# TensorE's attention and retention heads, written out before, become two loops that run at run time

## Chip, core and metric

One core of one Trainium2 chip. The metric is the device time of one execution in microseconds (us), less is better. Each kernel is run several times and the median counts.

## What is computed

One inference step of one layer of a decoder, for a prompt of 512 positions (`x_prompt`) and 8 single-token samples (`x_sample`), with model width 2048, all in float32. Cut to what matters here:

```python
def layer(h, p, win_caches, ret_state, g_pre, w_in, ...):
    u = rms_norm(h, g_pre)
    z = jnp.einsum('bsd,de->bse', u, w_in)              # 2048 -> 22528 columns
    qa, ka, va, za, qr, kr, vr, zr, ga, gb = jnp.split(z, split_points, axis=-1)
    for g in range(N_GROUPS):                            # 3 dilated windows, 8 heads of 128
        o, l = dilated_band(q_g, k_g, v_g, DILATIONS[g], WINDOWS[g], slopes[g])
        ...
    ya = combine_groups(outs, lses)... * silu(za)
    yr, r_new = retention_chunkwise(qr, kr, vr, ret_state, retention_log_decay())   # 8 heads of 256
    yr = normed(yr) * g_ret * silu(zr)
    merged = sigmoid(ga) * (ya @ w_a_out) + sigmoid(gb) * (yr @ w_r_out)
    h = h + rms_norm(merged @ w_o, g_post)
    h = h + sigmoid(h @ w_ple_gate) * (p @ w_ple_proj)
    return h, new_win, r_new
```

For the samples the attention reads key and value caches of 128, 512 and 2048 rows, and the caches, moved on by one row, are outputs too.

## The kernel before

Every engine has one program of its own, and they are tied together by semaphores alone. Columns of the weights are worked through in units: a unit is 128 columns of `w_in` against all 520 positions (512 of the prompt and 8 samples). SyncE loads 1 MB of weights for it, ScalarE and VectorE split them into a high and a low part (`hi`, `lo`), and TensorE's `unit` multiplies in three passes over 16 tiles of the width and two halves of 260 positions: 3 x 16 x 2 = 96 matmuls at L475, into one of two accumulators. ScalarE takes the result out. The buffers are double, so that TensorE always has weights ready for the next unit.

The stages in order: a start (transposes, norm, a small projection); 8 attention heads of 10 units (q, k and v of three groups, and the gate z); 8 retention heads of 8 units; 8 gate groups of 4 units; three projections and the last, gated one. Between the units' matmuls TensorE does the work of the heads themselves, in fixed places named `hooks`: transposes of k and v (`head_rows`, L542), scores (`scores_far`, `scores_near`), the exchange of maxima and sums, the turn of the probabilities (`prob_turn`), the product with the values (`values`), and for the samples `row_turn`, `sample_values` and `sample_states`. `hooks[6][2]`, say, is done in unit 6 ahead of tile 2. The first attention head and the first two retention heads have other hooks than the rest; the rest are alike.

How the heads are issued differs by engine. SyncE, ScalarE, VectorE and GpSimd already run them as loops at run time (`count.loop`). TensorE's program has heads 1 to 7 of attention and 2 to 7 of retention written out, and uses `count.loop` only from the gate groups on (L754, L763, L770, L775, L797), with bodies of 384 and fewer matmuls.

What a wait waits for is kept by `count`, an object of class `Waits` with a `Tally` for each semaphore. `count.due(s)` gives the value that the next wait on `s` must reach. In written-out code that is a number. In a loop it is an expression in the loop's register `i`:

```python
    def next(self, skip=0):
        self.local += 1 + skip
        n = self.base + self.local
        return self.unit * n if self.i is None else self.unit * (self.i * self.rate + n)
```

`count.loop(n, rates, first)` needs the rate of each semaphore that is waited for in the body, how much it moves on in one pass, and checks it at the end of the body. The loop's own instructions (register, compare and branch) are recorded under L335.

Of the kernel before, what the change touches and what calls it, by code (L numbers as in the profile page):

```python
# [34 lines left out]
H = 8  # L35
# [49 lines left out]
def build(nc, x_prompt, x_sample, cache0, cache1, cache2, state, p_prompt, p_sample, g_pre, w_in, g_ret,  # L85
# [16 lines left out]
    def sem(name):  # L102
        return stack.enter_context(nc.semaphore(name))
# [93 lines left out]
    def sems(name, n):  # L197
        return [sem(f"{name}{i}") for i in range(n)]
# [7 lines left out]
    s_wready = sem("weights_ready")  # L206
    s_unit = sem("unit_done")
    s_accfree = sems("acc_free", 2)
    s_full = sems("aux_full", 4)
    s_free = sems("aux_free", 4)  # L210
    s_xt = sem("xT_ready")
    s_sq = sem("squares_ready")
# [14 lines left out]
    s_zT = sem("head_tile_ready")  # L227
    s_z = sem("silu_z_ready")
    s_knat = sem("k_rows_ready")
    s_vnat = sem("v_rows_ready")  # L230
# [6 lines left out]
    s_stats = sem("max_and_sum_ready")  # L237
    s_gap = sem("max_gaps_ready")
    s_weigh = sem("max_gaps_exponentiated")
    s_prob = sem("probs_ready")  # L240
# [6 lines left out]
    s_ks = sem("scaled_k_ready")  # L247
    s_pt = sem("probs_turned")
    s_vn = sem("ret_v_rows_ready")
    s_sm = sem("decayed_scores_ready")  # L250
# [18 lines left out]
    s_vprod = sem("weighted_v_ready")  # L269
# [8 lines left out]
    s_rnew = sem("sample_state_new")  # L278
# [178 lines left out]
    def _(pe):  # L457
        count = Waits(pe)
# [153 lines left out]
        def attention_head(first):  # L612
            hooks = {
                **({} if first else {0: {8: [row_turn]}}),
                4: {8: [lambda: head_rows(kT[:, 0, :], 3, 3)]},
                5: {8: [lambda: head_rows(kT[:, 1, :], 0, 3)]},
                6: {2: [lambda: head_rows(kT[:, 2, :], 0, 3)], 4: [lambda: scores_far(1)], 6: [lambda: scores_far(2)],
                    8: [lambda: scores_near(0)], 11: [lambda: scores_near(1)]},
                7: {6: [lambda: head_rows(vT[:, 0, :], 0, 3)], 13: [exchange]},
                8: {2: [lambda: head_rows(vT[:, 1, :], 0, 3)]},  # L620
                9: {1: [lambda: prob_turn(0)], 3: [lambda: prob_turn(1)], 5: [lambda: prob_turn(2)],
                    6: [lambda: head_rows(vT[:, 0, :], 0, 3)], 11: [lambda: prob_turn(3)], 15: [values]},
            }
            for j in range(UNITS_ATT):
                if first and j == 0:
                    unit(0, U_KS, tiles_due={k: 1 for k in U_KS})
                else:
                    unit(j % 2, hooks=hooks.get(j))

        attention_head(True)  # L630
        for h in range(1, H):
            attention_head(False)


# [84 lines left out]
        def retention_head(nth):  # L719

            hooks = {
                0: {8: [row_turn]} if nth == 0 else {12: [sample_scores]} if nth == 1 else {},
                2: {2: [sample_probs]} if nth == 1 else {8: [sample_values]} if nth == 2 else {},
                3: {8: [lambda: sample_states(0)]} if nth else {},
                4: {4: [lambda: ret_rows(rk, 0, 2, 0)], 8: [lambda: ret_rows(rk, 1, 0, 1)],
                    **({13: [lambda: sample_states(1)]} if nth else {})},
                5: {1: [lambda: ret_scores(0)], 5: [lambda: ret_scores(1)], 9: [lambda: ret_scores(2)],
                    13: [lambda: ret_scores(3)]},
                6: {2: [lambda: ret_rows(rv, 0, 0, 0)], 6: [lambda: ret_rows(rv, 1, 0, 1)]},
                7: {0: [vrow_turn], 1: [lambda: ret_values(0)], 5: [lambda: ret_values(1)], 9: [ret_state], 13: [ret_norm]},  # L730
            }
            for j in range(UNITS_RET):
                unit(j % 2, hooks=hooks.get(j))

        retention_head(0)
        retention_head(1)
        for h in range(2, H):
            retention_head(2)

        def sample_norm():  # L740
# [1225 lines left out]
```

## Time and profile before

| | |
|---|---|
| median of 3 runs | 3080.41 us (3079.71 to 3083.68) |
| profiled execution, its own time | 3083.68 us |
| its span, first to last instruction | 3082.1 us |
| TensorE matmul busy | 3016.6 us (98%) |
| TensorE weight loads busy | 2968.9 us (96%) |
| VectorE busy | 1128.8 us (37%) |
| ScalarE busy | 827.8 us (27%) |
| granted TensorE clock, mean | 0.989 of full |

PE is TensorE's matmuls, PEld its weight loads, and both come from one instruction stream; PEldq are the instructions that TensorE's sequencer handles itself (register, branch, semaphore). DVE is VectorE, ACT ScalarE, POOL GpSimd, SP SyncE. A row of a timeline has the start in us, the length in us, engine, line, operation, what is written and read, and the count of instructions merged into it; idle time ahead of it stands in brackets. A row of a line has the durations in ns (least, median, greatest) and the first and last start in us. A row of the windows has the stretch, its length, for each engine the busy us and the count of instructions, then the granted clock, the mean share of the 16 DMA engines that was busy, and GB/s. A queue's row has packets, MB and the time of its packets as a share of the 16 engines; q8 and q14 carry instructions, in packets of 16 KB (q8) and 8 KB (q14).

### The profile page before, as it was taken

The numbers are of one execution on the slowest core, as the hardware profiler recorded it, in microseconds if no ns is written. First come the engines' busy times: TensorE is split into PE (matmuls) and PEld (weight loads), VectorE is DVE, ScalarE is ACT, GpSimd is POOL, SyncE is SP. The second block draws the span as 40 slices with busy tenths as digits, with TensorE's granted clock in tenths as the row PEclk, the third lists the DMA queues.
The fourth block names the chain that finished last, engine by engine and source line by source line (L and its number), as shares of the span: only waits on it lengthen the run. The fifth ranks groups of instructions, "written<-read, shape, count | busy, mean of one in ns | idle before, by whom it ended". The sixth has DMA issues, their size and how long they took to land.

```text
span 3082.1 us, 58219 instructions
## 1 busy us (share of the span) xinstructions
PE 3016.6 (98%) x24438; PEld 2968.9 (96%) x24438; DVE 1128.8 (37%) x1325; ACT 827.8 (27%) x1065; POOL 370.7 (12%) x553
## 2 busy tenths in 40 slices
PE   7999999999999999999999999999999999998798
PEld 7999999999999999999999999999999999998798
DVE  5324233242332423354354354342122333423632
ACT  6222232222322222222222222222222221322322
POOL 2000000000000001121122022021001100100410
PEclk8999999999999999999999999999999999999899
DMA  9565646556475644464465465586665566655352
GB/s 312 186 201 193 225 166 224 199 193 230 158 235 191 194 145 138 148 193 139 147 195 154 137 189 164 162 262 233 211 202 183 177 224 210 226 190 161 99 182 76
DMA packets 534965, 574.55 MB, mean 186 GB/s; under 512 B 15561, under 2 KB 495625, under 8 KB 531593
## 3 DMA queue, kind: packets, MB, share of 16 engines
q1 hardware_dynamic: 490944, 428.31, 43.8%
q0 software_dynamic: 43856, 143.69, 14.2%
q8 instruction: 147, 2.41, 0.3%
q14 instruction: 18, 0.14, 0.0%
HBM read 515.67 MB, written 232.42 MB: 243 GB/s over the span
## 4 chain that ended last, share of the span: by engine, by line
PE 95%; DVE 2%; DMA 1%; ACT 1%; DVEq 0%; issue 0%; ACTq 0%; SPq 0%; POOL 0%; POOLq 0%
PE acc L475 85%; PE aux L646 1%; PE aux L656 1%; PE aux L665 1%; PE aux L715 1%; DVE stage_buffers L1666 1%; PE aux L547 1%; DMA stage_buffers<-in_x_prompt 1%; PE aux L603 0%; PE aux L554 0%; PE acc L538 0%; PE aux L639 0%; PE aux L673 0%; PE aux L574 0%; PE aux L706 0%; PE aux L588 0%
## 5 line engine op out<-in xcount | busy, mean ns | idle before, releaser
L475 PE MATMUL acc<-moving,weights 128*128 128x260 f32 x22080 | 2736.7, 285 | 13.0 <-DVE weights L1135 6.8
L475 PEld LDWEIGHTS acc<-moving,weights 128*128 128x128 f32 x22080 | 2680.1, 189 | 25.5 <-issue 14.4
L1135 DVE TENSOR_TENSOR weights<-raw_weights,weights 128x2048 fp32r<-128x2048 f32 (+1 forms) x242 | 538.8, 2226 | 1276.5 <-ACT weights L817 1262.0
L817 ACT ACTIVATE weights<-raw_weights 128x2048 fp32r<-128x2048 f32 (+1 forms) x242 | 451.3, 1865 | 214.3 <-PE acc L475 205.3
L892 ACT ACTIVATE stage_buffers<-acc 128x520 f32<-128x520 f32 x96 | 58.2, 606 | 799.4 <-PE acc L475 799.2
L898 ACT ACTIVATE stage_buffers<-acc 128x260 f32<-128x260 f32 x48 | 30.9, 643 | 395.4 <-PE acc L475 395.4
L1703 POOL DMA_DIRECT2D out<-stage_buffers x72 | 50.1, 696 | 672.4 <-DVEq L1218 506.5
L1024 ACT ACTIVATE stage_buffers<-acc 128x520 f32<-128x520 f32 x32 | 19.4, 606 | 265.6 <-PE acc L475 255.8
L1784 POOL DMA_DIRECT2D out<-stage_buffers x64 | 45.6, 718 | 132.9 <-DVEq L1443 116.0
L1427 DVE SCALAR_TENSOR_TENSOR stage_buffers<-stage_buffers,sampled 128x256 f32<-128x256 f32 x128 | 52.1, 479 | 21.3 <-ACT stage_buffers L971 21.3
L1736 POOL DMA_DIRECT2D stage_buffers<-in_cache_win x24 | 21.8, 908 | 289.8 <-DVE sample_keep L1308 194.1
L1680 DVE TENSOR_TENSOR stage_buffers<-stage_buffers 128x520 f32<-128x520 f32 x16 | 11.2, 700 | 117.3 <-ACTq L1112 117.3
L1703 POOL DMA_DIRECT2D sg_scr<-stage_buffers x32 | 17.4, 545 | 302.4 <-ACTq L1025 263.5
L1875 POOL TENSOR_TENSOR stage_buffers<-stage_buffers 128x520 f32<-128x520 f32 x16 | 27.1, 1698 | 218.8 <-DVE stage_buffers L1666 218.8
L1626 DVE TENSOR_TENSOR stage_buffers<-acc,stage_buffers 128x520 f32<-128x520 f32 x16 | 11.2, 700 | 112.1 <-PE acc L475 112.1
L1651 DVE TENSOR_TENSOR stage_buffers<-stage_buffers 128x520 f32<-128x520 f32 x16 | 11.2, 700 | 110.8 <-ACTq L1089 110.8
L489 PE MATMUL acc<-moving,weights 128*128 128x260 f32 x192 | 28.6, 308 | 18.2 <-DVE moving L1670 18.2
L1773 POOL DMA_DIRECT2D stage_buffers<-in_state_ret x64 | 45.4, 715 | 6.9 <-issue 4.3
L489 PEld LDWEIGHTS acc<-moving,weights 128*128 128x128 f32 x192 | 26.3, 209 | 20.7 <-issue 13.0
L1703 POOL DMA_DIRECT2D vrow_scr<-stage_buffers x8 | 4.1, 515 | 348.5 <-DVEq L1503 348.5
L1703 POOL DMA_DIRECT2D y_scr<-stage_buffers x24 | 13.2, 551 | 266.4 <-DVE stage_buffers L1521 125.7
L1777 POOL DMA_DIRECT2D stage_buffers<-vrow_scr x64 | 45.2, 711 | 0.0
(230 smaller groups left out, 1629.2 us busy)
## 6 DMA issues: line engine op xcount, KB each, us to landing
raw_weights<-in_w_in SPq DMA_DIRECT2D x176, 1024.0 KB, 5.9
out<-in_cache_win SPq DMA_DIRECT2D x128, 1023.5 KB, 8.7
out<-in_cache_win SPq DMA_DIRECT2D x32, 1022.0 KB, 7.9
out<-stage_buffers POOLq DMA_DIRECT2D x120, 256.0 KB, 4.0
stage_buffers<-in_cache_win POOLq DMA_DIRECT2D x48, 512.0 KB, 7.3
stage_buffers<-in_state_ret POOLq DMA_DIRECT2D x64, 256.0 KB, 4.8
raw_weights<-in_w_r_out SPq DMA_DIRECT2D x16, 1024.0 KB, 5.8
raw_weights<-in_w_o SPq DMA_DIRECT2D x16, 1024.0 KB, 5.8
```

Source lines behind the costliest of these rows:

```text
L475: mm = pe.matmul(acc[:, par, half, 0:HC], W[:, par, wp, k, :], U[:, up, k, a:b], start=(k == ks[0] and n == 0), stop=(k == ks[-1] and n == 2))
L489: mm = pe.matmul(acc[:, par, half, 0:HC], W[:, par, wp, k, :], U[:, up, k, a:b], start=(k == 0 and n == 0), stop=(k == KD - 1 and n == 2))
L547: mm = pe.transpose(aux[:, bank, tb * P:(tb + 1) * P], src[:, tb * P:(tb + 1) * P], ident[:])
L817: act.activation(W[:, par, 0, 0:k], raw[:, par, 0:k], ACT.Copy).then_inc(s_whi, 1)
L892: act.activation(halves(dst), acc[:, par, :, 0:HC], func, scale=scale).then_inc(ready, 1)
L898: act.activation(in_residue_order(dst)[:, 0:HC // RES], by_residue(acc[:, par, 0, 0:HC]), ACT.Copy, scale=1.0)
L1135: dve.tensor_tensor(W[:, par, 1, 0:k], raw[:, par, 0:k], W[:, par, 0, 0:k].bitcast(F32), ALU.subtract).then_inc(s_wready, 1)
L1427: dve.scalar_tensor_tensor(out=r_st[:, half, b, j, :], in0=r_v[:, half, b, :], scalar=zs[:, bass.ds(h * 2 * NS + at, 1)], in1=r_st[:, half ...
L1703: pool.dma_start(dst, src).then_inc(stored, 16)
L1773: pool.dma_start(r_st[:, half, b], state[0, half * HB + b, bass.ds(h, 1)].rearrange("o (j p) e -> p (o j) e", p=P)).then_inc(s_rst[half], 16)
L1777: pool.dma_start(r_v[:, half, b].rearrange("p (e c) -> p e c", e=2), v_src[b:b + 1].broadcast_to([P, 2, P])).then_inc(s_rst[half], 16)
L1784: pool.dma_start(ret_s[0, half * HB + b, bass.ds(h, 1)].rearrange("o (j p) e -> p (o j) e", p=P), r_st[:, half, b]).then_inc(s_rnewst[half ...
```

## The change

Both Python loops over the heads in TensorE's program become `count.loop`, with the rates of all semaphores that a head waits for. Nothing else is changed: the body of a head, the order of the matmuls and the programs of the other engines are as before.

```diff
         attention_head(True)
-        for h in range(1, H):
+        with count.loop(H - 1, [(s_wready, 10), (s_accfree[0], 5), (s_accfree[1], 5), (s_zT, 9), (s_free[0], 3),
+                                (s_free[1], 3), (s_free[2], 3), (s_free[3], 8), (s_stats, 1), (s_prob, 1), (s_vnat, 3), (s_pt, 4)],
+                        first=1) as h:
             attention_head(False)
...
         retention_head(0)
         retention_head(1)
-        for h in range(2, H):
+        with count.loop(H - 2, [(s_wready, 8), (s_accfree[0], 4), (s_accfree[1], 4), (s_zT, 6), (s_free[0], 5),
+                        (s_free[1], 6), (s_free[2], 2), (s_free[3], 3), (s_sm, 4), (s_vn, 2), (s_ks, 2),
+                        (s_sq, 2), (s_vprod, 1), (s_rnew, 2)], first=2) as h:
             retention_head(2)
```

## Rows read from the trace of the kernel before

**Rows 1.** The page: busy time, share of the span and instructions of each engine.

```profile
PE 3016.6 (98%) x24438; PEld 2968.9 (96%) x24438; DVE 1128.8 (37%) x1325; ACT 827.8 (27%) x1065; POOL 370.7 (12%) x553
```

**Rows 2.** The page: chain that ended last, by engine and by line.

```profile
PE 95%; DVE 2%; DMA 1%; ACT 1%; DVEq 0%; issue 0%; ACTq 0%; SPq 0%; POOL 0%; POOLq 0%
PE acc L475 85%; PE aux L646 1%; PE aux L656 1%; PE aux L665 1%; PE aux L715 1%; DVE stage_buffers L1666 1%; PE aux L547 1%; DMA stage_buffers<-in_x_prompt 1%; PE aux L603 0%; PE aux L554 0%; PE acc L538 0%; PE aux L639 0%; PE aux L673 0%; PE aux L574 0%; PE aux L706 0%; PE aux L588 0%
```

**Rows 3.** TensorE's waits, the two longest: who waited, for whom, us, times.

```profile
PE acc L489 <- DVE moving L1670: 18.2, 10, 12.7
PE acc L475 <- DVE weights L1135: 6.8, 2, 4.4
```

**Rows 4.** Windows of one attention head and one retention head, TensorE.

```profile
322.82:450.84 128.02, 128.02 (x1067) 1.00 0.61 201
...
1310.01:1423.03 113.02, 113.02 (x887) 1.00 0.54 164
```

**Rows 5.** Line L335, a jump back in the gate loop, 2276 to 2277.

```profile
L335 PEldq ALU_OP  x1: 32/32/32, 2276.5 to 2276.5; - x1
L335 PEldq COMPARE_BRANCH  x1: 208/208/208, 2276.6 to 2276.6; - x1
L335 PEldq FUSED_REGOPS  x1: 44/44/44, 2276.8 to 2276.8; - x1
```

**Rows 6.** Timeline of TensorE, 2079 to 2372.

```profile
2079.56 291.47 PE L475 MATMUL acc<-moving,weights 128*128 128x260 f32 x2424
```

**Rows 7.** Timeline of TensorE, 194.7 to 242.

```profile
194.57 46.38 PE L475 MATMUL acc<-moving,weights 128*128 128x260 f32 x384
```

**Rows 8.** Line L466, 568 to 573.

```profile
L466 PEldq EVENT_SEMAPHORE  x1: 51/51/51, 570.8 to 570.8; - x1
```

**Rows 9.** Timeline of TensorE, 568 to 580.

```profile
572.00 6.74 PE L475 MATMUL acc<-moving,weights 128*128 128x260 f32 x54
```

**Rows 10.** Line L466, 1420 to 1425.

```profile
L466 PEldq EVENT_SEMAPHORE  x1: 51/51/51, 1422.9 to 1422.9; - x1
```

**Rows 11.** Timeline of TensorE, 1418 to 1440.

```profile
1422.47 17.74 PE L475 MATMUL acc<-moving,weights 128*128 128x260 f32 x143
```

**Rows 12.** DMA queues, seven attention heads, 188.7 to 1084.8: packets, MB, share.

```profile
q8 instruction: 58, 0.95, 0.4%
```

**Rows 13.** DMA queues, six retention heads, 1308.5 to 1986.6.

```profile
q8 instruction: 42, 0.69, 0.4%
```

**Rows 14.** DMA queues, gate loop, first pass, 2094 to 2140.1.

```profile
q8 instruction: 3, 0.05, 0.5%
```

**Rows 15.** DMA queues, gate loop, other five passes, 2140.1 to 2370.8, all queues.

```profile
q1 hardware_dynamic: 39921, 39.38, 52.4%
q0 software_dynamic: 1600, 5.33, 6.0%
q14 instruction: 1, 0.01, 0.0%
```

**Rows 16.** DMA issues of the run: count, KB each, median us to landing.

```profile
row_scr<-mean_d POOLq DMA_DIRECT2D x8, 36.0 KB, 1.8
...
vrow_scr<-stage_buffers POOLq DMA_DIRECT2D x8, 8.0 KB, 5.0
```

**Rows 17.** Windows at the end of an attention and of a retention head.

```profile
570.80:573.50 2.70, 2.70 (x25) 2.70 (x25) 0.00 (x0) 0.49 (x1) 0.00 (x0) 1.00 0.01 3
1422.50:1425.10 2.60, 2.60 (x21) 2.36 (x20) 0.00 (x0) 1.87 (x2) 0.00 (x0) 1.00 0.01 3
```

**Rows 18.** Timeline, 515 to 517.5: a copy of ScalarE and a weight load.

```profile
515.62 0.67 ACT L899 ACTIVATE stage_buffers<-acc 128x252 f32<-128x252 f32 x1
...
516.34 0.44 PEld L547 LDWEIGHTS aux<-ident,stage_buffers 128*128 128x128 f32 x4
```

**Rows 19.** Line L472, 2373 to 2374.

```profile
L472 PEldq EVENT_SEMAPHORE  x1: 51/51/51, 2373.3 to 2373.3; - x1
```

**Rows 20.** Timeline of weight loads, 2366 to 2376.

```profile
2373.40 2.86 PEld L475 LDWEIGHTS acc<-moving,weights 128*128 128x128 f32 x17 [2.58 <-issue]
```

## The prediction

> **What bounds the kernel now.** I read the page first: TensorE is busy 98% of the span, as matmul and as weight load, and no other engine reaches 40% [rows 1]. The chain that ended last says the same: 95% of it is TensorE, 85% the matmuls of L475 [rows 2]. The list of TensorE's waits is short: the two longest sums are 18.2 us, ahead of the last stage (L489), and 6.8 us in two waits [rows 3]. The windows then show how regular those stretches are: each attention head takes 128.0 us and each retention head 113.0, with TensorE busy in all of it and the granted clock full [rows 4]. So there is no slack on this engine. Anything that keeps TensorE from its next instruction comes out at the end one for one, and no other engine's gain can matter.
>
> **The change part by part.** It touches TensorE's program alone. Attention heads 1 to 7 and retention heads 2 to 7, written out before, become two loops that run at run time, of 7 and 6 passes. The matmuls, their order, the semaphores and the other engines stay. Three things differ.
>
> *1. The branches.* A pass ends with an add, a taken COMPARE_BRANCH of 208 ns, and the next pass's first register operation 0.2 us after the branch began [rows 5]. The kernel has such loops already. In the gate stage 2424 matmuls, of which 2304 are in the loop of six passes, run in 291.47 us, 120.2 ns each [rows 6]. Straight-line code takes 46.38 us for 384, 120.8 ns each with the last one's tail [rows 7]. Five taken branches thus cost nothing visible. What hides them is the sequencer's lead: it handles the semaphore wait of the next head's first unit at 570.8 [rows 8], while that unit's matmuls start near 572.7 (6 matmuls of 0.12 us after 572.00) [rows 9]. That is a lead of about 2.0 us. In retention it takes the same wait at 1422.9 [rows 10], and 18 matmuls of the old unit that start at 1422.47 run until 1424.7 or later [rows 11]: 1.8 us or a little more. I use 2.0 for both. Branches alone: 11 x 0 = 0. If that cover were gone: 11 x 0.2 = 2.3 us.
>
> *2. Where the code comes from.* The instruction queue q8 brings TensorE's code in pieces of 16 KB. It brings 58 in the seven attention heads, 8.3 a head, about 136 KB [rows 12]. It brings 42 in six retention heads, 7.0 a head, 115 KB [rows 13]. In the first pass of the gate loop it brings 3 [rows 14], and in the other five passes none: the queues listed there are q1, q0 and another engine's q14 [rows 15]. So a body of three pieces, and the one behind it, stays on the engine, and a jump back finds it. The new bodies are over twice as long, and longer still by the register operations. No row shows what happens when a jump goes back 8 pieces or 7.
>
> If the target is no longer there, the sequencer stands until it has been fetched. The price of a fetch: the packets took 0.4% of 16 engines in 896 us, 57 us over 58 pieces, 1.0 us each [rows 12]. That is the lower bound, and with it the lead covers all. To it comes what every transfer has between issue and landing; the small store of 36 KB (row_scr) shows 1.8 us in all, so about 1.7 beside its own data. That gives 1.0 + 1.7 = 2.7 us. The upper bound is the 5.0 us of the 8 KB store to vrow_scr [rows 16]. I take 2.7, since at both places where the jump will stand the queues are quiet: the DMA share is 0.01 from 570.8 to 573.5, and 0.01 from 1422.5 to 1425.1 [rows 17], so nothing stands ahead of the fetch.
>
> Exposed per jump: 0.2 for the branch + 2.7 - 2.0 of lead = 0.9 us. Attention jumps back 6 times: 5.4 us. Retention jumps back 5 times: 4.5 us. Bounds: 0 at a fetch of 1.0; at 5.0 it is 3.2 us x 11 = 35 us. The later pieces of a pass cost nothing, as they don't today: a piece lasts 128.0 / 8.3 = 15 us, and is fetched while the one ahead runs.
>
> The Trainium skill (Runtime: NRT & Kernel Launch, section Instruction fetch mechanics) says that TensorE's instruction memory is a FIFO of 128 KiB filled in blocks of 16 KiB, and that a taken branch to a block outside the window must wait for a fetch. By this rule 8.3 pieces are too many and the attention jumps miss, as I have it, which gives the 5.4 us; retention's 7 and a bit stand at the edge. The same section says that the memory is only two such lines; the five passes without a fetch speak against it, since their body alone has three.
>
> *3. Waits against registers.* In a loop the value of a wait must be computed: one ALU_OP of 32 ns for most [rows 5]. A head has 47 waits in attention. An estimate from the code: some 35 more short instructions per head, beside 2 x 1067 matmuls and weight loads [rows 4], all handled in the lead, so cost 0. If the lead were gone, 7 x 35 x 0.03 = 8 us in attention and as much again in retention. One effect remains. Some waits, now on the matmul itself, may move onto the register operation ahead of it, and so stop the sequencer rather than the engine. That matters only where the semaphore comes just in time. ACT's copy ends at 516.29 and the weight load of L547 that waits for it starts at 516.34 [rows 18]; the third piece of keys in unit 6 is this place, the second piece of values in unit 8 and the turn of the sampled rows in the next unit 0 look the same. After a late wait of the sequencer's own, taken at 2373.3, the weight load starts at 2373.40 [rows 19, 20], so about 0.1 us is lost in place of nearly none. Between 0 and 3 places x 7 heads x 0.1 = 2.1 us; I take half, 1.0 us. Behind the waiting instruction stands everything of TensorE; ACT and DVE shift with it, and nothing else waits longer.
>
> **Sum.** 5.4 + 4.5 + 1.0 = 10.9 us. The profiled execution took 3083.68 us around a span of 3082.1; it is the slowest of the three and 3.3 us above their median. Against itself it would come to 3094.6; against the median of 3080.41 to 3091.3, and that is what I give.
>
> **Rivals.**
> *A. Nothing is exposed (not slower).* The place is the jump back, the mechanism the 2.0 us lead: if all 8.3 pieces stay on the engine, or if a fetch lasts under 1.8 us, the 11 jumps cost 0 and only the 1.0 us of late waits is left: 3081.4. For it: the gate loop costs nothing, and the small store lands in 1.8. Against it: bodies two and a half times longer than any loop that is shown to stay.
> *B. Attention fetches, retention stays.* 5.4 + 1.0 = 6.4 us: 3086.8. It turns on whether retention's 7 pieces and the next stay where attention's 8.3 don't. The Trainium skill's 128 KiB (same page and section) would give this too if retention's body just fits.
> *C. A jump costs more than one fetch.* If the target lies at the end of a piece, the next one is needed at once: a second 2.7 us, uncovered, at each of the 6 jumps of attention, 16.2 more: 3107.5. A second fetch that overlaps the first adds only its 1.0 us: 6 more, 3097.3. If a fetch lasts as long as the upper bound, 3080.4 + 35 + 1 = 3116.
> *D. The change gains.* Fewer pieces fetched, so less DMA beside the loads. They are 0.4% of the engines' time [rows 12], and TensorE waits for no load in these heads, so 0: it would be no faster.
>
> **How the numbers follow.** Forecast (all 11 jumps, one partly hidden fetch each; own range 3086 to 3097): 0.38. A: 0.27. B: 0.15. C: 0.17. D or another gain: 0.03. The range takes in A and most of C: 3081 to 3104. About 0.2%, 6 us, is what a measurement of this kernel can tell from no change. Slower by more: the forecast nearly whole, half of B and C, 0.37 + 0.08 + 0.17 = 0.62. Within: A, the other half of B and what is left, 0.35. Faster: 0.03.
>
> **What the profile after would show.** With the fetches: q8 still brings some 8 pieces in each attention pass; the branch at L335 of each pass is followed by a gap in the sequencer's records of 2 to 3 us, and by idle time of TensorE ahead of the first L475 of the head, named issue, of 0.9 us, 11 times; attention heads of 128.9 us, retention heads of 113.9 where they were 113.0. Step 2 is wrong if q8 is silent after the first pass of a loop, or if it brings pieces and TensorE shows no idle time. Step 3 shows in the start of L547 against the end of ACT L899, and wrong in heads longer than the gap at the jump explains. An idle time of 2 us or more at attention's jumps and not at retention's is C. I would be wrong altogether if a wait of DVE or ACT for TensorE, or one of SP for its loads, showed up on the chain inside these heads.

## The result

| | before | after |
|---|---|---|
| median | 3080.39 us (4 runs, 3079.71 to 3083.68) | 3132.48 us (4 runs, 3132.25 to 3133.17) |
| profiled execution, its own time | 3083.68 us | 3126.95 us |
| its span | 3082.1 us | 3125.4 us |

The ratio of the medians is 1.0168 (95% interval 1.015 to 1.0185): the kernel became 52 us slower. 3091.3 had been forecast, and the range ended at 3104. The profiled execution of the changed kernel is not among its four runs, and is 5.5 us faster than their median.

In the page of the changed kernel only TensorE is busier than it was, and by little: PE has 3026.9 us where it had 3016.6, and PEld 2975.1 where it had 2968.9 [rows 1]. The other engines have the same to 1 us, and the chain is TensorE's as before [rows 2]. New is the idle time ahead of L475 that no other engine ends. The first rows are the page's lines on busy time, the chain and that group (last columns: idle time before it, and the part that ended as "issue").

```profile
PE 3026.9 (97%) x24438; PEld 2975.1 (95%) x24438; DVE 1128.4 (36%) x1325; ACT 827.4 (26%) x1065; POOL 369.7 (12%) x553
...
PE 94%; DVE 2%; issue 1%; ACT 1%; DMA 1%; DVEq 0%; ACTq 0%; SPq 0%; POOL 0%; POOLq 0%
...
L475 PE MATMUL acc<-moving,weights 128*128 128x260 f32 x22080 | 2748.1, 285 | 45.2 <-issue 32.7
```

The waits of TensorE from the first attention jump to the first retention jump hold two lines (us in total, times, longest). The second lies in the written-out retention heads and was there before at the same 2.7. The first is twelve idle times for six jumps.

```profile
PE acc L475 <- issue: 23.2, 12, 2.4
PE aux L689 <- DVEq L1466: 2.7, 1, 2.7
```

The same view of the retention loop has five idle times for five jumps.

```profile
PE acc L475 <- issue: 8.2, 5, 1.9
```

The instruction queue brings 11 pieces in the first attention pass and 9 in the first retention pass (packets, MB, share):

```profile
q8 instruction: 11, 0.18, 0.5%
...
q8 instruction: 9, 0.15, 0.5%
```

What the sequencer does there is in the lines of L335. First the attention loop's first jump, then retention's first, then a jump of the gate loop, which is as it was in [rows 5]. (L335, engine, operation: durations in ns, first and last start.)

```profile
L335 PEldq COMPARE_BRANCH  x1: 3352/3352/3352, 314.4 to 314.4; - x1
L335 PEldq FUSED_REGOPS  x1: 50/50/50, 317.8 to 317.8; - x1
```

```profile
L335 PEldq COMPARE_BRANCH  x1: 3717/3717/3717, 1459.1 to 1459.1; - x1
```

```profile
L335 PEldq COMPARE_BRANCH  x1: 208/208/208, 2275.3 to 2275.3; - x1
```

A branch that stays within loaded code is recorded with 208 ns. One that has to fetch is recorded with the whole fetch: all eleven of the new loops have 3330 to 3823 ns. TensorE's timeline at the same two jumps:

```profile
315.82 0.64 PE L475 MATMUL acc<-moving,weights 128*128 128x260 f32 x4
317.97 0.86 PE L475 MATMUL acc<-moving,weights 128*128 128x260 f32 x5 [1.50 <-issue]
320.77 6.92 PE L475 MATMUL acc<-moving,weights 128*128 128x260 f32 x43 [1.94 <-issue]
```

```profile
1458.56 2.71 PE L475 MATMUL acc<-moving,weights 128*128 128x260 f32 x18
1463.06 7.21 PE L475 MATMUL acc<-moving,weights 128*128 128x260 f32 x58 [1.79 <-issue]
```

At each of the six attention jumps there are two pauses: 1.49 to 1.90 us, five matmuls, and 1.94 to 2.39 us. Retention has one, of 1.44 to 1.89 us.

A third loss is seen only in the granted clock. The windows of 1 us at the first jump show it (stretch, its length, PE busy and matmuls, granted clock, DMA share, GB/s).

```profile
320.00:321.00 1.00, 0.23 (x2) 1.00 0.00 0
321.00:322.00 1.00, 1.00 (x10) 0.96 0.09 16
322.00:323.00 1.00, 1.00 (x6) 0.50 0.25 77
...
324.00:325.00 1.00, 1.00 (x6) 0.50 0.97 289
325.00:326.00 1.00, 1.00 (x9) 0.84 1.08 314
```

After the second pause TensorE runs at 0.50 of its clock, 1.2 GHz in place of 2.4, for some 3 us: matmuls then start 0.217 us apart and not 0.120. This comes after each of the six double pauses, for 11 to 25 matmuls, 104 in all, and after one of the five pauses of retention, for 16. By those rows it is 120 x 0.097 = 11.6 us. These matmuls count as busy, which is why PE has more of it.

The heads as windows (PE busy and matmuls, clock): the first attention pass, the fourth, the first retention pass and the third. Before, they took 128.02 and 113.02 us [rows 4].

```profile
314.36:447.91 133.55, 130.11 (x1067) 0.99 0.59 193
715.62:850.78 135.16, 131.04 (x1067) 0.97 0.59 191
1459.08:1574.13 115.05, 113.26 (x887) 1.00 0.53 161
1688.93:1805.60 116.67, 114.78 (x887) 0.99 0.53 159
```

The two profiled executions can be lined up matmul by matmul, 24438 in each. The seven attention heads of the loop cost 37.7 us more than they did (5.5 to 7.4 a jump), and the six of retention 10.9 (1.7 to 2.0 at four jumps, 3.65 at the third, where the clock fell too). That is 48.6 us for the two loops. All the rest of the program is 5.3 us shorter, mostly since before lost clock after waits near 2016 and 2374 (granted clock 0.72 in 6 us each) and this execution did not: 48.6 - 5.3 = 43.3 = 3126.95 - 3083.68. These drops elsewhere come and go from one execution to the next. The medians differ by 52.1, and the 3.5 us from 48.6 to there stay open: no timed run shows its places, only that its mean granted clock is 0.985 to 0.986 where the profiled execution had 0.987.

What the 48.6 us consist of: first pauses at attention 10.2, at retention 8.2, second pauses 13.1, the clock 11.6, late waits 0.7 (below), together 43.8. Each pause also costs more than its idle time, since the first two matmuls behind it start late: by the line-up 1.76 and 2.20 us for the first two pauses of 1.50 and 1.94, and 0.26 us more than the idle time at fourteen of the seventeen, 0.43 at three. That is 5.0 us in all, and with it the 48.6 are accounted for to 0.2 us.

### The profile page after: what moved, and what is told of

Its sections match the earlier page's. It is cut to its first block, busy times and chain, and to the rows that moved or that the text cites. A ratio compares the mean times of both kernels' runs of the same rounds, so it can differ in the third digit from the quotient of the medians.

```text
span 3125.4 us, 58547 instructions
## 1 busy us (share of the span) xinstructions
PE 3026.9 (97%) x24438; PEld 2975.1 (95%) x24438; DVE 1128.4 (36%) x1325; ACT 827.4 (26%) x1065; POOL 369.7 (12%) x553
## 4 chain that ended last, share of the span: by engine, by line
PE 94%; DVE 2%; issue 1%; ACT 1%; DMA 1%; DVEq 0%; ACTq 0%; SPq 0%; POOL 0%; POOLq 0%
PE acc L475 84%; PE aux L648 1%; PE aux L658 1%; PE aux L667 1%; PE aux L717 1%; DVE stage_buffers L1670 1%; PE aux L547 1%; PE aux L603 0%; PE aux L554 0%; PE aux L641 0%; PE aux L675 0%; PE aux L708 0%; PE acc L538 0%; PE aux L574 0%; PE aux L588 0%
## 5 line engine op out<-in xcount | busy, mean ns | idle before, releaser
L475 PE MATMUL acc<-moving,weights 128*128 128x260 f32 x22080 | 2748.1, 285 | 45.2 <-issue 32.7
L475 PEld LDWEIGHTS acc<-moving,weights 128*128 128x128 f32 x22080 | 2687.6, 189 | 61.7 <-issue 49.3
L1431 DVE SCALAR_TENSOR_TENSOR stage_buffers<-stage_buffers,sampled 128x256 f32<-128x256 f32 x128 | 52.1, 479 | 13.7 <-ACT stage_buffers L975 13.6
```

What stands on the lines that cost most here:

```text
L475: mm = pe.matmul(acc[:, par, half, 0:HC], W[:, par, wp, k, :], U[:, up, k, a:b], start=(k == ks[0] and n == 0), stop=(k == ks[-1] and n == 2))
L1431: dve.scalar_tensor_tensor(out=r_st[:, half, b, j, :], in0=r_v[:, half, b, :], scalar=zs[:, bass.ds(h * 2 * NS + at, 1)], in1=r_st[:, half ...
```

## The experiments

**One loop at a time.** What each loop costs by itself, and whether the two costs add.

```diff
         attention_head(True)
-        for h in range(1, H):
+        with count.loop(H - 1, [...], first=1) as h:
             attention_head(False)
 # retention_head stays written out
```

> Only the attention loop stays; the retention heads are written out as before. Fetch theory: the six jumps back of attention carry two pauses each and a stretch at the lower clock, 5.6 to 7.2 us a jump in the changed kernel's profile, so 35 to 42 us over the kernel before (3115 to 3122). Rival, late register waits: the cost is spread over all heads by the number of waits (47 against 43 a head), so attention would have about 55% of the 52 us, 28 us, and heads with no pause at the jump.

Measured: 3117.65 us (3116.81 to 3119.14) against 3080.71 for before, ratio 1.0124 (1.0108 to 1.0141): 36.9 us. Every attention jump has its two pauses again.

```diff
         retention_head(1)
-        for h in range(2, H):
+        with count.loop(H - 2, [...], first=2) as h:
             retention_head(2)
 # attention_head stays written out
```

> Only the retention loop stays. Fetch theory: five jumps with one pause of 1.4 to 1.9 us each, 2.0 us a head with what follows, so 8 to 12 us over before (3088 to 3092). It and the run with attention's loop alone should add up to the 52 us. Rival, late register waits: about 24 us.

Measured: 3091.45 us (3088.81 to 3093.31), ratio 1.0035 (1.0023 to 1.0048): 10.7 us. Each of the five jumps has one pause, 1.42 to 1.70 us. The two costs sum to 47.6 of the 52.1, near the 48.6 of the line-up. So rival B (retention's code stays) is out, and an attention jump costs 6.2 us where a retention jump costs 2.1. A cost by the number of register waits, spread over the heads, is out too: it would have given retention alone some 24 us, and the last attention head of the changed kernel, which ends without a jump back, is 0.07 us longer than it was.

**Why attention pauses twice.** The second pause comes after the same five matmuls at all six jumps. A piece of 16 KB is taken as 256 instructions (an estimate: in the trace of before, the 15029 records of TensorE's stream in the seven heads over the 58 pieces of [rows 12] give 259), and in the compiled program the attention loop's target stands 12 instructions ahead of the end of such a piece. The trace agrees: between the end of the branch and the second pause it has 12 records, two register operations, five weight loads and five matmuls. If rival C's mechanism is the cause, 28 short instructions ahead of the loop, which push the target over the end, must remove six pauses and leave eleven. They are waits that were met long ago, two lines of the source to one instruction of the program.

```diff
         attention_head(True)
+        for _ in range(56):          # 28 instructions in the program
+            pe.wait_ge(s_ident, 16)
         with count.loop(H - 1, [...], first=1) as h:
```

> Both loops, and 28 more short instructions (waits on a semaphore that was reached long ago) ahead of the attention loop, so that the target of its jump moves from 12 instructions ahead of a 16 KB block's end into the start of the next block. Theory that the second pause is the fetch of the next block: it vanishes, the first stays at 1.5 to 1.9 us, and with it goes most of the stretch at the lower clock: 2.0 to 2.5 us a jump in place of 5.6 to 7.2, so 20 to 30 us less than the changed kernel, 3103 to 3112. Rival (the second pause belongs to the length of the body, 8.5 blocks, or to a register wait in unit 0): it stays, 3132.

Measured: 3104.83 us (3102.35 to 3107.44), ratio 1.0079 (1.0062 to 1.0095): 24.1 us above before and 27.7 below the changed kernel. The timeline at the first jump, now with one pause:

```profile
318.21 0.97 PE L475 MATMUL acc<-moving,weights 128*128 128x260 f32 x6
321.10 6.02 PE L475 MATMUL acc<-moving,weights 128*128 128x260 f32 x48 [1.92 <-issue]
```

And the windows behind the first and the second jump, of the changed kernel and then of this one:

```profile
320.00:330.00 10.00, 9.23 (x64) 0.83 0.68 237
...
453.00:463.00 10.00, 8.26 (x56) 0.83 0.67 238
```

```profile
320.00:330.00 10.00, 8.90 (x74) 1.00 0.68 227
...
453.00:463.00 10.00, 10.00 (x85) 1.00 0.69 235
```

Both losses go together: the second pauses (13.1 us) and the lower clock, which follows one jump of eleven here (15 matmuls near 712). By the line-up the seven attention heads cost 13.9 us over before, where they cost 37.7. The added instructions cost a pause of 1.2 us once, as they aren't wholly hidden in the lead.

**Fewer jumps.** Two attention heads a pass leave two jumps, with retention written out. If the cost is per jump, a third of the first experiment's should remain; if the loss came from the code fetched in a pass or from the waits on registers, nearly all of it.

```diff
-        with count.loop(H - 1, [(s_wready, 10), ...], first=1) as h:
+        with count.loop((H - 1) // 2, [(s_wready, 20), ...], first=1) as h:
             attention_head(False)
+            attention_head(False)
+        attention_head(False)
```

> Retention written out; attention in a loop of three passes of two heads and the last head behind it: two jumps back in place of six, with the target where the changed kernel has it. The number of waits against registers is nearly the same (six heads of seven). Fetch theory: cost goes with the jumps, 2 x (5.6 to 7.2) = 11 to 15 us, 3092 to 3095. Rival, waits against registers or the memory of code in general: six sevenths of what the attention loop alone costs stays, 30 us or more.

Measured: 3095.12 us (3093.62 to 3096.48), ratio 1.0051 (1.0034 to 1.0067): 14.4 us. At its two jumps the pauses are 1.57 and 2.40, and 1.59 and 2.03 us, and there are no others in the attention heads. A third of the first experiment's 36.9 would be 12.3, which lies within this run's interval (10.5 to 20.6 us); nearly all of the 36.9 would lie far outside. The cost is one of jumps; that the pass is twice as long doesn't show.

**What the lead is worth.** The pause should be the fetch less what TensorE still has in hand when the branch is reached. That lead is a count of instructions (some 35 by the records), so slow matmuls among them make it longer. The turn of the sums, four matmuls in 1.88 us, was moved from tile 13 to 15 of the last unit. Retention alone is a loop here.

```diff
-                7: {0: [vrow_turn], ..., 9: [ret_state], 13: [ret_norm]},
+                7: {0: [vrow_turn], ..., 9: [ret_state], 15: [ret_norm]},
```

> Retention loop only, with ret_norm (four slow matmuls of 0.44 us) moved from tile 13 to tile 15 of unit 7 in all retention heads, so that it lies among the 35 instructions which the sequencer is ahead at the jump. Theory that the pause is the time of a fetch less the sequencer's lead in time: the lead grows by some 1 us, the pause falls from 1.4-1.9 to 0.4-0.9 us, and the cost over the kernel before from 8-12 us to 3-6. Rival, the pause is a fixed stop of the engine after a jump: it stays at 1.4-1.9.

Measured: 3086.93 us (3085.56 to 3088.77) against 3080.37 for before, ratio 1.0022 (1.0012 to 1.0032). That is 6.6 us, where the retention loop alone cost 10.7. The same jump in that kernel and in this one, timeline and branch:

```profile
1421.58 1.88 PE L673 MATMUL aux<-stage_buffers,mean_rk 128*128 128x512 f32 x4
1422.90 2.71 PE L475 MATMUL acc<-moving,weights 128*128 128x260 f32 x18
1427.07 7.19 PE L475 MATMUL acc<-moving,weights 128*128 128x260 f32 x58 [1.46 <-issue]
```

```profile
L335 PEldq COMPARE_BRANCH  x1: 3390/3390/3390, 1423.4 to 1423.4; - x1
```

```profile
1423.61 1.88 PE L673 MATMUL aux<-stage_buffers,mean_rk 128*128 128x512 f32 x4
1424.92 1.27 PE L475 MATMUL acc<-moving,weights 128*128 128x260 f32 x6
1426.89 7.33 PE L475 MATMUL acc<-moving,weights 128*128 128x260 f32 x59 [0.70 <-issue]
```

```profile
L335 PEldq COMPARE_BRANCH  x1: 3865/3865/3865, 1422.8 to 1422.8; - x1
```

The fetch is no shorter (here the branch is even 0.5 us longer) and the pause is half: TensorE stops 2.2 us after the branch began in the one, 3.4 us in the other. The five pauses are 0.70, 0.63, 0.59, 0.17 and 0.21 us. The move costs 1.4 us once elsewhere, since a wait at L687 grew from 2.7 to 4.1.

**How much code stays.** Before has a gate loop with a body of 3.0 pieces and no fetch. With two gate groups a pass the body has 6.1 pieces, with three 9.1 (both counted in the compiled program, as retention's 7.1 and attention's 8.5; the traces have 1554, 1812 and 2173 records of TensorE's stream in a pass with two gate groups, a retention head and an attention head). All else is as in before.

```diff
-        with count.loop(H - 2, [(s_wready, 4), ...], first=2) as i:
+        with count.loop(3, [(s_wready, 8), ...], first=1) as i:
             gates({})
+            gates({})
```

> The kernel before, with two gate groups in each pass of the gate loop: body 1554 instructions, 6.1 blocks of 16 KB, two jumps back. If at least 8 blocks stay (body, part of one more, and the next one fetched ahead): no fetch after the first pass, branch 208 ns, same time as before. If fewer stay: each of the two jumps takes 3.4 us in the branch and pauses TensorE by about 1.4 us, 3 us in all.

Measured: 3081.1 us (3079.17 to 3084.73) against 3080.37, ratio 1.0007 (0.9998 to 1.0017): no difference. The lines of L335 and the queues from the first jump to the end of the loop:

```profile
L335 PEldq COMPARE_BRANCH  x2: 213/224/235, 2180.4 to 2272.7; - x2
```

```profile
q1 hardware_dynamic: 32269, 32.34, 53.4%
q0 software_dynamic: 1280, 4.26, 6.0%
q14 instruction: 1, 0.01, 0.0%
```

There is no q8: 6.1 pieces stay.

```diff
-        with count.loop(H - 2, [(s_wready, 4), ...], first=2) as i:
+        with count.loop(2, [(s_wready, 12), ...], first=1) as i:
             gates({})
+            gates({})
+            gates({})
```

> The kernel before, with three gate groups in each pass: body 2330 instructions, 9.1 blocks, one jump back. Theory: the one jump misses, branch 3.3 to 3.8 us, pause about 1.4 us, 1.5 us in all over before, hard to tell by time and plain in the trace. Rival (only the retention and attention bodies' own waits make the pause): branch 208 ns.

Measured: 3088.2 us (3085.82 to 3090.51), ratio 1.0027 (1.0016 to 1.0038): 7.8 us for a single jump, far above what had been expected. The branch, TensorE's timeline and the windows around it:

```profile
L335 PEldq COMPARE_BRANCH  x1: 5950/5950/5950, 2228.1 to 2228.1; - x1
```

```profile
2225.81 4.49 PE L475 MATMUL acc<-moving,weights 128*128 128x260 f32 x36
2234.33 5.87 PE L475 MATMUL acc<-moving,weights 128*128 128x260 f32 x34 [4.02 <-issue]
```

```profile
2226.00:2228.00 2.00, 2.00 (x19) 1.00 1.09 320
2228.00:2230.00 2.00, 2.00 (x19) 1.00 1.82 658
2230.00:2232.00 2.00, 0.31 (x3) 1.00 0.04 8
...
2234.00:2236.00 2.00, 1.67 (x9) 0.68 0.04 8
```

That 9.1 pieces don't stay was expected. The price had been taken from jumps where the queues are quiet, as in [rows 17]. Here the branch begins amid loads (DMA share 1.09, then 1.82; a packet counts where it starts, so a share can pass 1), and the packet with the code is seen 3.4 us after the branch began, where it was 1.0 us at the attention jumps. So the branch lasts 5.95 us and not 3.3 to 3.8. That the loads hold the packet back is argued from this one jump, not shown. Some 16 matmuls at the lower clock follow: 4.0 + 1.6 = 5.6 us, and the gate loop costs 5.8 by the line-up with before. The other 2 us of the 7.8 stay open.

**All remedies at once.** Target moved (as in the third experiment), two attention heads a pass, three retention heads a pass, and the late turn of the sums: three jumps remain of eleven.

```diff
+        for _ in range(56):
+            pe.wait_ge(s_ident, 16)
+        with count.loop((H - 1) // 2, [(s_wready, 20), ...], first=1) as h:   # 2 heads a pass
...
+        with count.loop((H - 2) // 3, [(s_wready, 24), ...], first=1) as h:   # 3 heads a pass
...
-                ..., 9: [ret_state], 13: [ret_norm]},
+                ..., 9: [ret_state], 15: [ret_norm]},
```

> Loops with what the runs so far point to: two attention heads a pass (2 jumps) with the target at the start of a block, three retention heads a pass (1 jump), and ret_norm two tiles later. Fetch theory: 2 x 1.7 us in attention, about 0.5 us in retention, 1.4 us for the late norm in retention head 1, so 5 to 6 us over before: 3085 to 3087, with 45% less code. Rival (long bodies or many waits against registers cost by themselves): above 3092.

Measured: 3100.42 us (3097.6 to 3105.13) against 3080.51, ratio 1.0063 (1.0047 to 1.008). That is 13 us above the expected range and in the range of its rival, a cost of long bodies or of register waits. The sum of pieces that each worked alone does not hold, but the trace doesn't show the rival's spread either: the heads between the attention jumps are within 0.1 us of before. TensorE's waits from 314 to 2100:

```profile
PE acc L475 <- issue: 4.9, 3, 2.4
PE aux L693 <- DVEq L1472: 4.1, 1, 4.1
PE aux L721 <- DVEq L1453: 3.3, 1, 3.3
```

The retention jump pauses 0.17 us, as hoped. The two attention jumps pause 2.39 and 2.32 us, since their branches take 4231 and 4169 ns, and 14 to 15 matmuls at the lower clock follow each. The wait at L721 (for VectorE, near 1821) is new, with 30 matmuls at the lower clock behind it, 10 of L721 itself and 20 of L475. By the line-up with before, attention's heads cost 8.6 us, the added instructions 1.5, L693 1.4 and retention's heads 7.2, together 18.7 of the 19.9 us; all but 0.4 of retention's is that new wait and what follows it. Why VectorE is late can be followed back in the trace. Its products start 7.3 us later than the line-up gives, for they wait for ScalarE's L981, which waits for GpSimd's load from `vrow_scr`:

```profile
1812.68 2.01 ACT L981 ACTIVATE stage_buffers<-stage_buffers,small 128x2048 f32<-128x2048 f32 x1 [10.72 <-DMA stage_buffers<-vrow_scr]
```

GpSimd issues these loads 4.1 us later than it did. Of this 1.4 us is there from its first store to `y_scr` on, which waits for the late turn of the sums, and 2.7 us come with the second store, behind which GpSimd goes on after 6.1 us where it did after 3.5. Then the loads themselves take 3.2 us longer. So the late turn has a part in it, through another engine; why the store and the loads took longer stays open.

**Where the target stands in a piece.** The attention branches of the last kernel took 4.2 us where 3.3 to 3.9 had been seen. Either the place of the target within its piece matters, or another fetch was under way. Here both loops are as in the change, but 34 waits ahead of each unit but the first of the first head put the targets 115 and some 90 instructions ahead of a piece's end.

```diff
+                    for _ in range(34 if first else 0):
+                        pe.wait_ge(s_ident, 16)
                     unit(j % 2, hooks=hooks.get(j))
```

> The changed kernel with short waits spread over the first attention head, so that both targets lie inside a block, attention's about 115 and retention's about 90 instructions ahead of the block's end. Theory that the next block is asked for as soon as the first has come: 115 instructions are 7 us of matmuls, longer than a fetch, so one pause of 1.5 to 1.9 us a jump and a time as with the target at the block's start, about 3105. Rival (after a jump each block is asked for only when it is reached): a second pause some 55 matmuls behind the first, and a time as the changed kernel's, 3132.

Measured: 3111.89 us (3105.7 to 3113.6), ratio 1.0093 (1.0077 to 1.011). All jumps have one pause: of the three places tried for the attention target, only the one just ahead of a piece's end gives a second. The time is 7 us above the 3105 that had been expected. By the line-up the two long jumps cost 4.2 and 4.5 us and the other attention jumps 1.8 to 2.3, and a lower clock behind the last retention jump costs 1.6 more. Branches are 3312 to 3856 ns at nine jumps and 4213 and 4498 ns at two. The second jump is one of these: its branch, the timeline, and q8's row from 445 to 448 (packets, MB, share).

```profile
L335 PEldq COMPARE_BRANCH  x1: 4213/4213/4213, 446.1 to 446.1; - x1
```

```profile
450.57 5.63 PE L475 MATMUL acc<-moving,weights 128*128 128x260 f32 x32 [2.37 <-issue]
```

```profile
q8 instruction: 2, 0.03, 6.3%
```

Two packets stand there and not one: the piece behind the loop's end, asked for in the ordinary way, is under way when the branch asks for its own. At both long jumps, and at both attention jumps of the kernel with all remedies, there is such a packet that starts within 0.3 us of the branch's start. Where it starts 0.6 to 1.0 us ahead (the other four attention jumps here) or there is none near, the branch is short. The place of the target doesn't decide it: all six attention jumps here share one, and the third experiment has the same place as the kernel with all remedies, with branches of 3.3 to 3.8 us. That the two hinder one another is argued from this, not shown: no kernel took the packet away and left all else.

## Why the prediction was wrong

It had the direction and, in step 2 and rival C, the mechanisms. It made step 2's loss too small, took the second fetch for unlikely, and left one loss out.

*Step 1, the branches.* Right. A branch that stays in loaded code still costs nothing, 208 ns in the gate loop and 213 to 235 with 6.1 pieces.

*Step 2, that the jumps miss.* Right for both loops: q8 brings 11 pieces in an attention pass and 9 in a retention pass, and all eleven branches stand still for more than 3.3 us. The limit lies between 6.1 and 7.1 pieces. The Trainium skill (Runtime: NRT & Kernel Launch, section Instruction fetch mechanics) gives TensorE 128 KiB in blocks of 16 KiB. The trace agrees: 6.1 pieces and the next one are within 8, 7.1 and the next one are not. Its "only 2 cache lines" is contradicted once more, by the loop of 6.1.

*Step 2, the price.* This term failed first. 0.2 + 2.7 = 2.9 us was forecast for a branch with its fetch; it is 3.3 to 3.8. The term was built from a store's landing time [rows 16]. At the first jump the packet is seen 1.0 us after the branch began, takes 0.9 us, and 1.5 us pass until the sequencer's next instruction; over the eleven the packet takes 0.9 to 1.4 us and the last part 1.4 to 1.6. The lead was about right: 2.1 us in attention and 2.2 in retention against 2.0. The difference is small in the fetch, but the pause is what is left over, so 0.4 to 0.9 us more in the branch, and some 0.1 us until the first matmul, double it: 10.2 + 8.2 = 18.4 us in place of 5.4 + 4.5 = 9.9.

*Rival C.* This is what happened at attention, and it had been given 0.17 and not the likeliest place. The second fetch is almost uncovered: 13.1 us in six places, 16.2 forecast. The place of the target in its piece can be counted before anything runs, once the loop is compiled, and moving it by 28 instructions took 27.7 us off. The prediction left it to chance. Its test, "2 us or more at attention's jumps and not at retention's", holds when the two pauses of a jump are added.

*What no step had.* The granted clock. Two pauses with five matmuls between them leave TensorE at 1.2 GHz for 11 to 25 matmuls: 10.1 us in attention, more than the whole of step 2 was thought to cost. The trace of before had the sign of it: behind the wait of [rows 20] the granted clock is 0.72 over 6 us, with 15 matmuls at 1.2 GHz. The prediction treated idle time as if its price were its length.

*Step 3.* Right in kind and small. At the third piece of keys ScalarE's copy ends at 526.59 + 0.67 = 527.26 and the weight load starts 0.12 us later, where it was 0.05 [rows 18].

```profile
526.59 0.67 ACT L903 ACTIVATE stage_buffers<-acc 128x252 f32<-128x252 f32 x1
...
527.38 0.42 PEld L547 LDWEIGHTS aux<-ident,stage_buffers 128*128 128x128 f32 x4
```

Two such places a head lose about 0.05 us each, which is 0.7 us over seven heads, 1.0 forecast; by the line-up the first head without its jump is 0.07 us longer, the second 0.12. The rest of each head runs matmul by matmul as before, so the short register operations cost nothing.

So 10.9 us had been summed where the loops cost 48.6: 8.5 more in step 2's price, 13.1 in second fetches, 11.6 in the clock, and the rest in what a pause costs beyond its idle time. The upper end of the range stopped below rival C, and no case had C together with the clock.

## What to carry to other kernels

A loop at run time on the engine that bounds the kernel costs nothing while its body stays loaded (6.1 pieces of 16 KB here), and 1.6 to 2.3 us a jump once it doesn't, with quiet queues and at full clock. Count the body in pieces and look where the target falls in its piece before pricing anything: a target just ahead of the end costs a second fetch, which nothing hides (1.6 to 2.4 us here). If such a loop is wanted, make few jumps, put slow instructions just ahead of the branch where no other engine waits for them, look at what the queues do at the jump, and price a pause on TensorE with the clock that it may lose after it.

## What the runs showed of the hardware

- COMPARE_BRANCH on TensorE's sequencer is recorded with the wait for its code: 208 to 235 ns when loaded, 3.3 to 3.9 us with quiet queues, 4.2 to 4.5 us with another piece of code under way, 5.95 us at the one jump amid loads.
- The pause of the engine is that less a lead of some 35 instructions, so it depends on what these are: 1.4 to 1.9 us behind fast matmuls in retention, 0.2 to 0.7 us with four slow ones among them.
- The granted clock went to 0.50 at all fourteen double pauses of the changed kernel, attention alone and two heads a pass (1.4 to 2.0 us and 1.6 to 2.4 us, with five matmuls between), at one of them already between the two. It did so after all five single pauses of 2.3 us or more (two in the kernel with all remedies, two with the targets mid-piece, one in the gate loop), and after three of thirty of 1.4 to 2.0 us. The Trainium skill (TensorE: Matmul & The Clock Gate, Part 1) says that the clock follows how busy the engine has been, and these rows agree in kind.
- Such drops also follow the ordinary waits near 1206, 2016, 2374 and 2655 (times of before), the last three in some executions and not in others, so parts of a program that are the same differ by up to 5 us between two profiles.
